# Three convolution chunks in place of two behind the row sums, one less at the end of the seventeenth attention step

## The diff under test

One chunk is moved from behind the product with V of the seventeenth step (u = 16) to behind the row sums. The number of chunks stays 96, and their order stays; every chunk between the two places is done one place earlier among the attention work.

```diff
-        CONV_STEPS = [(2, 1), (2, 3), (2, 3), (3, 3), (2, 3)] * 3 + [(3, 5), (4, 4)]
+        CONV_STEPS = [(2, 1), (2, 3), (2, 3), (3, 3), (2, 3)] * 3 + [(3, 5), (4, 3)]
...
             scores(0)
             conv_next(2)
             row_sums()
-            conv_next(2)
+            conv_next(3)
             for u in range(LAST + 1):
                 if u < LAST:
                     scores(u + 1)
```

## The program it belongs to

```python
z = jnp.einsum('bld,de->ble', h, p['w_in'])            # columns: q | k | v | gb | gc | u
o = diff_attention(q, k_all, v_all, lam)               # softmax(s1) - lam * softmax(s2), times v
y_conv = gb * short_conv(gc * u, p['conv_w'])          # width 3, centred
out = jnp.einsum('ble,ed->bld', jnp.concatenate([o, y_conv], axis=-1), p['w_o'])
```

## The kernel as it stood

| what | value |
|---|---|
| median of three runs | 663.37 us |
| span of the profiled execution | 661.8 us |
| PE busy | 637.2 us, 96% |
| DVE busy | 509.4 us, 77% |
| ACT busy | 403.0 us, 61% |
| PE on the chain that ended last | 85% |
| PE matmuls of the conv chunks, lines 1918 and 1922, 288 each | 87.1 and 77.0 us busy |
| granted TensorE clock, in tenths, by slices | 9 all through (8 in the last) |

### One profiled run, no edit

One profiled execution on the slowest core, in us unless ns is written; L12 is line 12 of the kernel. 1 busy time (PEld: TensorE's weight loads), 2 busy tenths in 40 slices (PEclk: granted clock), 3 DMA queues, 4 the chain that ended last, 5 costly groups with the idle time before them and its releaser, 6 DMA issues.

```text
span 661.8 us, 11049 instructions
## 1 busy us (share of the span) xinstructions
PE 637.2 (96%) x3570; PEld 524.5 (79%) x3570; DVE 509.4 (77%) x750; ACT 403.0 (61%) x628; POOL 116.0 (18%) x183
## 2 busy tenths in 40 slices
PE   3999999999999999999999999999999999999993
PEld 0577767889999999888787888888888888888872
DVE  2667566757575766776679899898989999899995
ACT  5552113345555564763347498888888888888873
POOL 2042000166000000100014700000000000280341
PEclk9999999999999999999999999999999999999998
DMA  9975777549211135496398999999999999999776
GB/s 328 386 260 181 267 251 247 168 125 352 64 49 56 57 105 155 133 329 209 128 313 299 381 416 418 420 420 420 420 420 420 420 420 418 412 404 377 299 266 158
DMA packets 77275, 188.18 MB, mean 284 GB/s; under 512 B 7959, under 2 KB 29516, under 8 KB 77236
## 3 DMA queue, kind: packets, MB, share of 16 engines
q1 hardware_dynamic: 65120, 152.07, 61.9%
q0 software_dynamic: 7520, 22.49, 10.0%
q10 hardware_dynamic: 4598, 13.15, 4.9%
HBM read 166.13 MB, written 21.54 MB: 284 GB/s over the span
## 4 chain that ended last, share of the span: by engine, by line
PE 85%; DVE 5%; DMA 3%; SPq 2%; ACT 2%; issue 1%; POOL 1%; ACTq 0%; POOLq 0%; DVEq 0%
PE ps L2183 23%; PE ps L2203 12%; PE ps L1894 10%; PE ps L1918 8%; PE ps L1950 7%; PE ps L1922 5%; PE ps L1994 3%; PE ps L1971 3%; PE ps L1827 2%; PE ps L1985 2%; PE ps L2159 2%; SPq L471 2%; PE ps L1792 1%; PE ps L2220 1%; DMA qkv_mem<-in_w_mod 1%
## 5 line engine op out<-in xcount | busy, mean ns | idle before, releaser
L2183 PE MATMUL ps<-split_ring,split_rows 128*128 128x512 f32 x714 | 167.2, 392 | 0.4 <-DVE split_rows L1612 0.2
L1529 DVE TENSOR_TENSOR split_ring<-qkv_mem,split_ring 128x1024 fp32r<-128x1024 f32 x123 | 142.9, 1224 | 21.5 <-ACT split_ring L993 21.5
L2183 PEld LDWEIGHTS ps<-split_ring,split_rows 128*128 128x128 f32 x714 | 132.7, 188 | 28.8 <-DVE split_ring L1529 0.8
L993 ACT CAST split_ring<-qkv_mem 128x1024 fp32r<-128x1024 f32 x123 | 120.1, 1052 | 9.3 <-ACT catT_mem L1098 9.3
L1918 PE MATMUL ps<-split_rows,split_ring 128*128 128x384 f32 x288 | 87.1, 349 | 0.0
L2203 PE MATMUL ps<-split_ring,split_rows 128*128 128x512 f32 x360 | 86.4, 395 | 0.0
L2203 PEld LDWEIGHTS ps<-split_ring,split_rows 128*128 128x128 f32 x360 | 66.6, 188 | 13.7
L1922 PE MATMUL ps<-split_rows,split_ring 128*128 128x256 f32 x288 | 77.0, 280 | 0.0
L1529 DVE TENSOR_TENSOR split_ring<-raw_ring,split_ring 128x1024 fp32r<-128x1024 f32 x64 | 74.3, 1222 | 0.0
L1894 PE MATMUL ps<-split_ring,split_rows 128*128 128x512 f32 x288 | 68.0, 393 | 0.0
L993 ACT CAST split_ring<-raw_ring 128x1024 fp32r<-128x1024 f32 x64 | 62.4, 1047 | 1.1 <-DMA raw_ring<-in_w_exp_up 1.1
(11 more groups left out here) (372 smaller groups left out, 896.0 us busy)
## 6 DMA issues: line engine op xcount, KB each, us to landing
qkv_mem<-in_w_exp_gate SPq DMA_DIRECT2D x64, 512.0 KB, 8.3
qkv_mem<-in_w_exp_up SPq DMA_DIRECT2D x60, 512.0 KB, 7.1
raw_ring<-in_w_exp_down SPq DMA_DIRECT2D x60, 512.0 KB, 8.1
raw_ring<-in_w_mod SPq DMA_DIRECT2D x26, 512.0 KB, 4.6
qkv_mem<-in_w_mod SPq DMA_DIRECT2D x32, 256.0 KB, 7.1
expert_rows<-catT_mem ACTq DMA_DIRECT2D x14, 512.0 KB, 6.5
expert_rows<-work POOLq DMA_DIRECT2D x26, 256.0 KB, 5.9
raw_ring<-in_w_in SPq DMA_DIRECT2D x12, 512.0 KB, 6.3
```

The source lines that it names most:

```text
L993: nc.scalar.copy(moe_split(tile, j, r, 0), moe_raw(tile, j, r)).then_inc(S["hi"], 1)
L1529: tt(moe_split(tile, j, r, 1), moe_raw(tile, j, r), moe_split(tile, j, r, 0).bitcast(F32), ALU.subtract).then_inc(S["lo"], 1)
L2183: ins = mm(ps[:, j, :], rows[:, s, k * P:(k + 1) * P], moe_split(tile, j, k // 2, m)[:, (k % 2) * N:(k % 2 + 1) * N], start=(k == 0 and s ...
```

## Forecast, written ahead of the run

TensorE was taken to bound the stretch. The first boundary's 0.3 us net and 8.0 us for the others, with nothing given back, made 663.4 + 8.3, 671.7 us; 671.5 us was predicted, range 667.5 to 674 us.

## Timing with the edit

Change in run time: +1.4%.

| | before | after |
|---|---|---|
| median | 663.74 us (663.34 to 664.57) | 673.38 us (672.36 to 673.84) |
| span of the profiled execution | 661.8 us | 670.6 us |
| PE busy | 637.2 us, 96% | 640.1 us, 95% |
| row sums' first product to the output projection's first | 125.43 us (135.54 to 260.97) | 135.19 us (135.88 to 271.07) |

The ratio is 1.014, with a 95% interval of 1.0126 to 1.0155: slower by 9.6 us of the medians. (A fourth run of the kernel before moved its median from 663.37 to 663.74 us.) In the trace, the stretch between the row sums and the output projection is longer by 9.76 us. The work after it is not: the last product of the gathered rows comes 9.9 us later than before. The profiled execution as a whole is only 8.8 us longer, because its last store landed sooner (3.3 against 4.5 us from issue to landing), which the medians do not repeat.

What follows compares the result with a forecast made beforehand.

Steps and rivals of the forecast that it cites:

- one hole of 0.41 us: Behind the row sums, TensorE waits 0.41 us for the first step's probabilities; a third chunk of 0.88 us could fill it.
- the gain is at most those 0.41 us: Behind the row sums, filling TensorE's only wait was claimed to save at most 0.41 us.
- all 11 boundaries would wait for the read-out: Between convolution groups, each next group's first chunk waits for the same bank's read-out; 8.3 us over all 11.
- nothing is given back at the seventeenth step: At the seventeenth step, removing a chunk saves nothing: the last chunk keeps its distance from the output projection.
- The first boundary at 0.3 us net: Between the first two groups, a wait of 0.7 us less the 0.41 us hole costs 0.3 us.
- The size of a wait: At group boundaries, TensorE waits 0.7 us after gc's copy by ScalarE, about 0.8 us after VectorE's u.
- 0.05 us from the end of the read-out to TensorE's next product: At group boundaries, TensorE was given 0.05 us to resume after a read-out, included in the 0.7 us after gc.
- The extra 0.1 us after gb: At boundaries after gb, a 0.95 us VectorE split ends later than the group, adding 0.1 us to the wait.
- 0.9 us for a boundary after gb: At three boundaries after gb, each wait was put at 0.9 us, including 0.1 us for VectorE's late split.

## Looking back

### Why the prediction was right

The change made the kernel slower, 673.38 against 663.74 us, because it moved every opening chunk of a convolution group to directly behind the closing chunk of the group before it. The convolution has 12 groups of 8 chunks, one pair of PSUM banks for all of them, and ScalarE or VectorE has to read a group out before the next may write. Before, each of the 11 boundaries between groups fell between two runs of chunks, and attention's work in between hid the read-out: TensorE waited at none of them. After, TensorE lost 0.82 us at each of four (behind gc, which ScalarE reads) and 0.90 us at each of seven (behind u and gb, which VectorE reads), 9.58 us together.

That this is the cause is shown by both kinds of run. With the chunk given back in the first or in the eighth attention step, so that a group follows the one before it at once at only 1 or 5 of the boundaries, the kernel took 664.19 and 667.73 us; with the extra chunk put into the first step in place of behind the row sums, which leaves 10 such boundaries, 673.32 us (before: 663.78 us on that chip). From the row sums' first product to the output projection's first, the stretch that holds all of the convolution's boundaries, these are 126.00, 129.79 and 134.84 us against 125.43 us: 3.79 us from one boundary to five, 9.41 us for ten, so 0.94 to 0.95 us each. And with the read-outs fed from other data and the waits left out, the schedule of the change took 699.92 us and that of before 700.68 us (both with more expert work, as tokens go to other experts; their intervals overlap), and the stretch 124.77 and 125.44 us: the same shift costs nothing once no first chunk waits.

What the page on PSUM of the Trainium skill ("PSUM — Partial Sum Buffer", section "PSUM bank collisions raise a hardware error") asks for is what the wait does: guard a bank by a semaphore, since TensorE's write and another engine's read of the same bank must not meet. No run here shows such a collision.

The prediction point by point:

- That TensorE bounds the stretch and has one hole of 0.41 us there, which a third chunk would fill: right. The idle time of the first step's transposes is gone in the kernel after. That the gain is at most those 0.41 us does not fit the traces: with the waits left out, the stretch is 0.67 us shorter with the shift. The hole itself is 0.47 us from start to start: the scores of the next step and the transposes behind them start 0.90 us apart before (138.49 and 139.39 us) and 0.43 us apart after (140.60 and 141.03 us).
- That all 11 boundaries would wait for the read-out: right, four for ScalarE's copy and seven for VectorE.
- That nothing is given back at the seventeenth step: right. From the last chunk's last 384-token product to the output projection's first it is 2.1 us in both traces (258.86 to 260.97 before, 268.96 to 271.07 after).
- The first boundary at 0.3 us net, its wait less the hole: with the chunk given back in the first step, so that only this boundary waits, the kernel took 664.19 against 663.78 us, a difference within the noise, and the stretch 0.57 us more (126.00 against 125.43 us). So the term was too small by about 0.3 us, of which the longer wait and the slower start told below are 0.2 us; the rest is not accounted for.
- The size of a wait, 0.7 us after gc and 0.8 us after u: too small, this is the term that was mis-sized, with 0.82 and 0.90 us measured. The sum allowed 0.05 us from the end of the read-out to TensorE's next product, which is what the transposes behind the softmax show before (139.34 to 139.39 us). At the boundaries it is 0.14 us: the copy from 138.94 lasts 0.48 us, to 139.42, and the chunk starts at 139.56; the gate from 150.68 lasts 0.56 us, to 151.24, and the chunk starts at 151.38.
- The extra 0.1 us after gb, for a split of weights that VectorE would still be busy with when the group ends: wrong in its reason. At the first such boundary, near 163 us, the split ended just as the group did, VectorE's product started 0.32 us after the group's last product started (163.04 to 163.36), as at the boundary after u (150.36 to 150.68), and both cost 0.90 us. That 0.9 us for a boundary after gb came out right is luck: two errors cancel.
- Not in the sum at all: a chunk that starts after a wait is slower in its first products. From its start to the next work it takes 1.04 us (139.56 to 140.60) against 0.97 us where the wait was left out (138.56 to 139.53); at the other boundaries it takes 0.05 to 0.08 us longer. Eleven times 0.07 us are 0.8 us. Why it is slower was not tried.

So 9.58 us of waits and 0.8 us of slower starts, less the 0.67 us that the shift is worth without waits, are 9.7 us by the rows, against 9.76 us in the stretch and 9.64 us between the medians. The prediction's terms summed to 8.3 us, too small by the sizes of the waits and the slower starts. 671.5 us was named; the time was 1.9 us above it, inside the range, and 0.4 us of that is the median of before, which moved from 663.37 to 663.74 us.

### What to carry to other kernels

Before filling a hole with a piece of a longer sequence, look at what the shift does to everything behind it: where a sequence shares one buffer between groups, the place at which a group ends among the other work is part of the schedule, and it moves with every piece. Price each boundary from the last product before the read-out to the first one behind it, not by the read-out alone: here 0.82 and 0.90 us were lost for read-outs of 0.48 and 0.56 us. Giving the piece back before the next boundary limits the loss, but is no gain where the piece itself opens a group: with the chunk given back in the first step the kernel took 664.19 against 663.78 us, which the noise does not part. Filling a short hole (0.41 us) is not worth a wait that is longer than itself.

### What the runs showed of the hardware that was not expected

- The idle times that the profile names understate such a wait. It sums 7.8 us over 11 boundaries where the distances from start to start show 9.58 us, since a product's modelled end lies 0.28 us behind its start, while inside a run its successor starts after 0.12 us.
- TensorE's resume after another engine's read-out was 0.14 us at the boundaries, but 0.05 us at the transposes behind the softmax (read-out of the chain to 139.34, start at 139.39, in the kernel before). Why these differ was not tried.
